# Turning the modulation rows and splitting x inside the first stage, and moving four modulation rows into the projection

## The chip, the cores and the metric

The kernel runs on one core of a Trainium2 chip. The metric is the device time of one execution in microseconds (us). Engines are named as in the profile: PE (TensorE matmul), PEld (its weight load), DVE (VectorE), ACT (ScalarE), POOL (GpSimd), SP (SyncE, which only issues transfers here). A name with q (SPq, ACTq, POOLq) is that engine's own queue of issued instructions.

## The reference, cut to what matters

One transformer layer over x of 2048 tokens by 1024 channels in fp32. Only the part ahead of attention is touched:

```python
mod = silu(c) @ w_ada + b_ada             # c: [1, 1024], w_ada: [1024, 6 * 1024]
sh_a, sc_a, gt_a, sh_f, sc_f, gt_f = split(mod, 6)
h = rms_norm(x, g_pre_attn) * (1 + sc_a) + sh_a
proj = h @ w_in                           # [2048, 1024] @ [1024, 3080]
# ... two attention head groups, output projection
x = x + gt_a * rms_norm(mixed, g_post_attn)
h = rms_norm(x, g_pre_ffn) * (1 + sc_f) + sh_f
# ... mixture of experts
x = x + gt_f * rms_norm(y, g_post_ffn)
```

So sh_a and sc_a are needed before the projection, and the other four sixths of the modulation only after attention.

## The kernel before, in words

Stages follow each other; each is a block in which every engine has its own instruction list, with semaphores between them, and a block ends when all engines are done. Three stages matter.

**modulate.** w_ada (25 MB) comes in 12 pieces of 512 columns (2 MB each) through a ring of two buffers, issued by SP with a broadcast piece of b_ada behind each. For the products (L248) silu(c) stands widened to 128 equal columns (`mod_cwide`) as stationary operand, so that each of the 12 products leaves its 512 values on all 128 partitions: 8 matmuls of 128x512 in fp32, which the trace records as 16. DVE adds the bias and finishes the row (L299 to L310). The first four pieces are shift and scale of the attention norm; they are turned to columns by PE in 16 transposes of 128x128 (L258), each followed by a DVE copy of one column. ACT squares x (L217), DVE normalises it (L326), and from piece 4 on PE turns four 128x512 chunks of x behind each piece's product (L238); ACT (L225) and DVE (L335) take turns in writing gain*x+shift into `hT`. Four finished rows are stored to DRAM at the end.

**split.** ACT writes `h_hi`, the fp32r rounding of hT (L351), and DVE `h_lo`, the rest (L357), in 8 pieces of 128x2048.

**project.** SP loads the 8 forget columns of w_in with zeros beside them; ACT and DVE split them into high and low part; PE makes four forget products (chunks of 512 tokens, 24 matmuls each: hi*hi, lo*hi, hi*lo over 8 k-tiles). Then come 8 units of weights (4 "diff", 4 "fox"), each of 12 chunks n: four of q, four of k, four of v; in diff units PE also rotates each of the q and k chunks (L495, one fp32 matmul of 128x512), in all units it turns the v chunks (L506). `acc` has four banks in turn, and PE starts chunk n once chunk n-4 has been copied out. DVE makes the log-sigmoid and running sum of the forget logits in six steps for each of the four chunks (L610 to L621), with Exp and Ln of each by ACT in between (L543, L545); PE's first unit waits for the last chunk to have left its bank:

```python
if n == 0:
    pe.wait_ge(s["forget_dve"], 2 + FSTEPS * (CH - 1))
```

In each kind the first three units run in a hardware loop (`Fori`) and the fourth is written out. After the last unit the block ends and attention begins with its loads.

## Time and profile before

| | us |
|---|---|
| median of 3 runs (3347.53 to 3348.93) | 3348.29 |
| the profiled execution | 3349.52 |
| its span, first to last instruction | 3347.6 |
| PE busy in the span | 2919.6 (87%) |
| mean granted TensorE clock | 0.938 of 2.4 GHz |

1.9 us of the profiled execution lie outside its span. Times in the rows count from the span's start. A row of instructions gives its start, its duration, engine, line, what it writes and reads, how many it merges, and in square brackets how long the engine had been idle and what ended that.

### The profile page before, as it was taken

How to read it: one execution, taken by the hardware profiler on the slowest of the kernel's cores; microseconds unless marked ns; L12 is line 12 of the kernel's file. 1: busy time of each engine (PE TensorE's matmuls, PEld its weight loads, DVE VectorE, ACT ScalarE, POOL GpSimd, SP SyncE). 2: the span in 40 equal slices, each digit the busy share in tenths (PEclk: the TensorE clock that was granted, in tenths of full speed). 3: DMA queues.
4: the chain of work that ended last, by engine and by line, in shares of the span. 5: the costliest groups of instructions: out<-in, count | busy, mean ns of one | idle time of the engine just before them, and what ended most of it. 6: DMA issues, size and time to landing. Idle time of an engine off the chain costs nothing. (4 is left out here: it accounts for less than half of the span.)

```text
span 3347.6 us, 43156 instructions
## 1 busy us (share of the span) xinstructions
PE 2919.6 (87%) x13535; PEld 2036.5 (61%) x13537; DVE 1212.5 (36%) x2830; ACT 914.6 (27%) x1637; POOL 209.7 (6%) x299
## 2 busy tenths in 40 slices
PE   5779999996999999999978994898989798899990
PEld 2457778884777789889867873443444344444440
DVE  2433231111897866756644555000000000000007
ACT  2321121111666654444443430000001000011104
POOL 0011110000000000000000000010101010011011
PEclk9989999997999999999989995998999899999995
DMA  8412223325333322322023324556564555644527
GB/s 293 170 64 97 92 88 107 105 100 158 90 100 93 84 71 85 85 76 81 25 72 112 111 84 175 227 202 249 200 236 179 227 227 234 238 161 177 199 83 301
DMA packets 128817, 481.78 MB, mean 144 GB/s; under 512 B 18236, under 2 KB 34652, under 8 KB 115104
## 3 DMA queue, kind: packets, MB, share of 16 engines
q1 hardware_dynamic: 105392, 389.57, 33.1%
q0 software_dynamic: 21168, 81.96, 6.7%
q10 hardware_dynamic: 2112, 8.39, 0.6%
q8 instruction: 82, 1.34, 0.2%
q14 instruction: 63, 0.52, 0.1%
HBM read 388.03 MB, written 91.83 MB: 143 GB/s over the span
## 5 line engine op out<-in xcount | busy, mean ns | idle before, releaser
L421 PE MATMUL prj_acc<-h_hi,prj_w_hi 128*128 128x512 f32 x800 | 329.4, 412 | 40.6 <-DVE prj_w_lo L598 30.3
L1614 PE MATMUL ex_yp<-ex_weights,ex_hidT 128*128 x752 | 358.0, 632 | 1.7 <-DVE ex_hidT L1683 1.7
L1590 PE MATMUL ex_gp<-ex_weights,ex_xT 128*128 x752 | 333.1, 596 | 1.8 <-ACT ex_xT L1648 1.8
L1597 PE MATMUL ex_up<-ex_weights,ex_xT 128*128 x752 | 330.5, 592 | 0.0
L421 PE MATMUL prj_acc<-h_hi,prj_w_lo 128*128 128x512 f32 x800 | 313.7, 392 | 0.0
L421 PE MATMUL prj_acc<-h_lo,prj_w_hi 128*128 128x512 f32 x800 | 313.2, 391 | 0.0
L880 PEld LDWEIGHTS fox_value<-unit_v,fox_probT 128*128 128x128 f32 x2176 | 271.7, 193 | 16.3 <-ACT fox_probT L910 6.1
L880 PE MATMUL fox_value<-unit_v,fox_probT 128*128 128x64 f32 x2176 | 276.8, 271 | 3.0 <-ACT fox_probT L910 2.6
L1614 PEld LDWEIGHTS ex_yp<-ex_weights,ex_hidT 128*128 128x128 f32 x752 | 150.9, 207 | 176.7 <-issue 176.7
L1590 PEld LDWEIGHTS ex_gp<-ex_weights,ex_xT 128*128 128x128 f32 x752 | 143.7, 191 | 182.9 <-issue 182.9
L1597 PEld LDWEIGHTS ex_up<-ex_weights,ex_xT 128*128 128x128 f32 x752 | 139.8, 191 | 157.8 <-issue 157.8
L1688 DVE COPY ex_y<-ex_yp 128x512 f32<-128x512 f32 x47 | 32.5, 692 | 474.3 <-PE ex_yp L1614 474.3
L421 PEld LDWEIGHTS prj_acc<-h_hi,prj_w_hi 128*128 128x128 f32 x800 | 151.4, 189 | 79.7 <-DVE prj_w_lo L598 30.6
L1648 ACT ACTIVATE ex_xT<-ex_ext 128x512 f32<-128x512 f32 x96 | 53.9, 596 | 500.7 <-PE ex_ext L1572 500.7
L900 ACT ACTIVATE fox_prob<-fox_prob,fox_low 128x128 f32<-128x128 f32 (+15 forms) x128 | 153.6, 1200 | 115.1 <-DVE fox_low L945 114.9
L846 PE MATMUL diff_score<-unit_k_both,unit_q_hi 128*128 128x512 f32 (+2 forms) x320 | 146.1, 457 | 38.5 <-DMA unit_v<-v_d 31.1
L900 ACT ACTIVATE diff_prob<-diff_prob,diff_low 128x128 f32<-128x128 f32 (+15 forms) x128 | 153.9, 1202 | 82.8 <-DVE diff_prob L949 81.3
L421 PEld LDWEIGHTS prj_acc<-h_lo,prj_w_hi 128*128 128x128 f32 x800 | 151.5, 189 | 37.7 <-issue 7.7
L421 PEld LDWEIGHTS prj_acc<-h_hi,prj_w_lo 128*128 128x128 f32 x800 | 151.3, 189 | 32.7
L869 PE MATMUL fox_tposed<-consts_sb,fox_prob 128*128 128x128 f32 x1088 | 163.9, 275 | 0.1
L880 PE MATMUL diff_value<-unit_v,diff_probT 128*128 128x128 f32 x1088 | 153.2, 283 | 7.2 <-ACT diff_probT L910 7.2
L945 DVE CUSTOM_DVE_ANT_0 fox_prob<-fox_score,unit_negf,fox_low 128x512 f32<-128x512 f32 (+3 forms) x192 | 124.8, 650 | 88.7 <-PE fox_score L847 51.0
(260 smaller groups left out, 4186.1 us busy)
## 6 DMA issues: line engine op xcount, KB each, us to landing
ex_weights<-in_w_gate SPq DMA_DIRECT2D x32, 2048.0 KB, 12.8
ex_weights<-in_w_up SPq DMA_DIRECT2D x32, 2048.0 KB, 18.2
ex_weights<-in_w_down SPq DMA_DIRECT2D x32, 2048.0 KB, 8.8
mod_w_ada<-in_w_ada SPq DMA_DIRECT2D x12, 2048.0 KB, 7.8
prj_w_raw<-in_w_in POOLq DMA_DIRECT2D x24, 512.0 KB, 4.6
unit_q_hi<-q_hi_d SPq DMA_DIRECT2D x32, 384.0 KB, 4.7
unit_q_lo<-q_lo_d SPq DMA_DIRECT2D x32, 384.0 KB, 5.1
mod_xs<-in_x ACTq DMA_DIRECT2D x4, 2048.0 KB, 11.8
```

The source lines that it names most:

```text
L421: mm = pe.matmul(bank, a_[:, k, :], b_[:, k, rhs_cols], start=(k == 0 and a_ is w_hi[w] and b_ is h_hi), stop=(k == KT - 1 and a_ is w_lo[w]))
L846: pe.matmul(sp_[n % SCORE_BANKS][:, 0:wide], q_hi[b][m][:, rows], k_both[b][m][:, cols], start=True, stop=False)
L869: mm = pe.transpose(tp_[g % TURN_BANKS][:, (k % TPB) * P:(k % TPB + 1) * P], prob[ring(i, m)][:, k * P:(k + 1) * P], t.ident)
L880: mm = pe.matmul(o, probT[n % 3][:, k, :], v[b][:, k * P + cols.start:k * P + cols.stop], start=(k == 0), stop=(k == i))
L900: act.activation(prob[r][:, 0:(i + 1) * P], prob[r][:, 0:(i + 1) * P], ACT.Exp, scale=-1.0, bias=low[:, r, chunks(i) - 1:chunks(i)], accum ...
L945: ins = dve.tensor_tensor_reduce(out=prob[r][:, c * BANK:c * BANK + wd], in0=sp_[n % SCORE_BANKS][:, 0:wd], in1=negf[m][:, c * BANK:c * BA ...
L1590: mm = pe.matmul(gp[:, :], xT[:, k, :], weight(slot, W_GATE, F, k, 0, F), start=(k == 0), stop=(k == KT - 1))
L1597: mm = pe.matmul(up[:, :], xT[:, k, :], weight(slot, W_UP, F, k, 0, F), start=(k == 0), stop=(k == KT - 1))
L1614: mm = pe.matmul(yp[h][:, :], hidT[:, k, :], weight(slot, W_DOWN, D, k, h * BANK, BANK), start=(k == 0), stop=(k == FT - 1))
L1648: act.activation(xT[:, h * TPB:(h + 1) * TPB, :], xtp[h][:, :].rearrange("p (b n) -> p b n", n=P), ACT.Copy).then_inc(s["x_copied"], 1)
L1688: dve.tensor_copy(y[:, BANK:], yp[1][:, :]).then_inc(s["y_copied_v"], 1)
```

## The change

In modulate:

- c, g_pre_attn and the two thirds of b_ada that are needed are loaded as rows and turned by one PE transpose; the lambda rows and small loads go through ACT's queue, and x's first three quarters behind them once silu(c) is made.
- Only 2048 columns of w_ada are taken, in 8 pieces of 256 columns (1 MB). silu(c) is no longer widened: one column of 8 k-tiles is stationary, so a product is a single row of 256 values. DVE copies it, and PE turns it by two matmuls of one column (`turn_row`).
- The two w_ada buffers lie in the space of x's last quarter, which is loaded when all 8 products are done.
- x is normalised in quarters, the first three between the pieces. After all columns are made, PE turns 32 chunks of 128x512, ACT writes each from PSUM into one of three `full` tiles with gain and shift, and h_hi and h_lo are made from that tile at once (every fourth h_hi by ACT). hT and the stage split are gone.
- The forget weights are loaded in this stage, once the squares are done.

In project:

- The forget steps: bias, minus-abs and min for all four chunks first, then all Exp, then all Ln (with the 1 added inside), then difference and scan. PE's first unit waits only for the bank of each chunk.
- The other 4096 columns of w_ada come in 16 pieces of 256 columns, issued by POOL, one in two chunks of the fox units. DVE multiplies and adds the 8 k-tiles (`sum_piece`, 8 instructions of 128x256); PE adds up the partitions with one fp32 matmul of 128x256 against ones, three chunks later; DVE copies one row of it (`copy_row`), SP stores it. In the last unit DVE finishes all four rows in two instructions of 4x1024.
- The fox units are written out instead of looped.

```diff
+        xs = [p.sb(f"xs{i}", [P, TPB, D]) for i in range(NG)]
+        w_ada = [xs[EARLY][:, 2 * i:2 * i + 2, :].rearrange("p a (b n) -> p (a b) n", n=WC) for i in range(2)]
...
+                for n in range(NW):
+                    if n >= 2:
+                        sp.wait_ge(s_mod, n - 1)
+                    sp.dma_start(w_ada[n % 2], a["w_ada"][0, :, n * WC:(n + 1) * WC].rearrange("(k p) n -> p k n", p=P)).then_inc(s_w[n % 2], 16)
+                sp.wait_ge(s_mod, NW)
+                load_x(sp, EARLY)
...
+                def fill(g):
+                    act.wait_ge(s_xt, g + 1)
+                    if g >= NF:
+                        act.wait_ge(s_lo, g - NF + 1)
+                    k = g % KT
+                    act.activation(full[g % NF][:, :], xtp[g % NX][:, :], ACT.Identity,
+                                   scale=t.attn_gain[:, k:k + 1], bias=t.attn_shift[:, k:k + 1]).then_inc(s_full, 1)
+                    if by_act(g):
+                        act.activation(chunk(t.h_hi, g), full[g % NF][:, :], ACT.Copy).then_inc(s_hia, 1)
...
+                act.activation(t.cact[:, :], cols[:, 3 * KT:4 * KT], ACT.Silu).then_inc(s_cact, 1)
+                for g in range(EARLY):
+                    load_x(act, g)
...
+                act.wait_ge(s_col, 3)
+                for g in range(NCH):
+                    if g == KT:
+                        square(EARLY)
+                    fill(g)
...
+                    for k in range(KT):
+                        mm = pe.matmul(modp[n % 2][:, :], t.cact[:, k:k + 1], w_ada[n % 2][:, k, :], start=(k == 0), stop=(k == KT - 1))
...
+                    dve.tensor_copy(mod_row[n % 2], modp[n % 2][:, :]).then_inc(s_mrow, 1)
+                    if n in NORMAL_AT:
+                        normalise(NORMAL_AT.index(n))
...
+                for g in range(NCH):
+                    if g == KT + 4:
+                        normalise(EARLY)
+                    hi_part(g)
+                    if g:
+                        lo_part(g - 1)
...
-                            pe.wait_ge(s["forget_dve"], 2 + FSTEPS * (CH - 1))
+                        if n < CH:
+                            pe.wait_ge(s["forget_biased"], n + 1)
...
+                        q = piece_at(kind, u, n, late=3)
+                        if q is not None:
+                            pe.matmul(modp[:, :], add_up[:, :], part_sum[q % 2], start=True, stop=True).then_inc(s["piece_product"], 1)
...
+                    for k in range(KT):
+                        if k == 0:
+                            ins = dve.tensor_scalar(part_sum[q % 2], piece[q % 2][:, k, :], t.cact[:, k:k + 1], None, ALU.mult)
+                        else:
+                            ins = dve.scalar_tensor_tensor(out=part_sum[q % 2], in0=piece[q % 2][:, k, :], scalar=t.cact[:, k:k + 1],
+                                                           in1=part_sum[q % 2], op0=ALU.mult, op1=ALU.add)
...
+                        q = piece_at(kind, u, n, late=4)
+                        if q is not None:
+                            copy_row(q)
+                        q = piece_at(kind, u, n)
+                        if q is not None:
+                            sum_piece(q)
...
+                        if final_step(kind, u, n, NPROJ - 2):
+                            finish_rows()
```

`piece_at(kind, u, n, late)` gives piece q when fox chunk 12u + n is chunk 2q + 1 + late. `xs` has NG = 4 quarters, EARLY is 3, NCH is 32, NF is 3 tiles, KT is 8, and NORMAL_AT is (3, 5, 6).

## Rows read from the trace of the kernel before

**Rows 1.** Windows: each engine's busy time, granted clock, DMA share and GB/s.

```profile
0.00:33.00 33.00, 0.00 (x0) 0.01 (x1) 4.42 (x21) 4.46 (x7) 0.20 (x4) 1.00 0.90 320
76.00:152.00 76.00, 71.54 (x259) 38.85 (x258) 32.33 (x50) 12.40 (x16) 0.00 (x0) 0.98 0.60 214
152.00:174.00 22.00, 0.00 (x0) 0.00 (x0) 18.58 (x11) 14.55 (x9) 0.00 (x0) 0.60 0.00 1
206.00:216.00 10.00, 0.41 (x2) 0.00 (x0) 6.67 (x9) 5.99 (x7) 0.00 (x0) 0.75 0.01 2
224.00:794.00 570.00, 563.78 (x2474) 453.07 (x2472) 134.36 (x182) 95.70 (x150) 60.04 (x53) 1.00 0.27 93
```

**Rows 2.** Timeline of the modulation products' matmuls.

```profile
33.46 8.81 PE L248 MATMUL mod_modp<-mod_w_ada,mod_cwide 128*128 128x512 f32 x16 [33.46 <-DVE mod_cwide L292]
...
98.01 8.83 PE L248 MATMUL mod_modp<-mod_w_ada,mod_cwide 128*128 128x512 f32 x16 [4.13 <-DMA mod_b_ada<-in_b_ada]
...
108.43 7.03 PE L248 MATMUL mod_modp<-mod_w_ada,mod_cwide 128*128 128x512 f32 x16
```

**Rows 3.** Issues by line, with median us to landing; then windows with GB/s last.

```profile
mod_w_ada<-in_w_ada SPq DMA_DIRECT2D x12, 2048.0 KB, 7.8
prj_w_raw<-in_w_in POOLq DMA_DIRECT2D x24, 512.0 KB, 4.6
mod_xs<-in_x ACTq DMA_DIRECT2D x4, 2048.0 KB, 11.8
...
36.00:39.00 3.00, 3.00 (x7) 1.29 (x6) 0.00 (x0) 2.84 (x6) 0.00 (x0) 1.00 1.02 416
```

**Rows 4.** Groups by line, 33 to 174 us: busy, mean ns, idle before.

```profile
L357 DVE TENSOR_TENSOR h_lo<-hT,h_hi 128x2048 fp32r<-128x2048 f32 x8 | 17.7, 2289 | 3.1 <-ACT h_hi L351 3.1
L217 ACT ACTIVATE mod_squares<-mod_xs 128x1024 f32<-128x1024 f32 x15 | 15.8, 1057 | 0.7
L225 ACT ACTIVATE hT<-mod_xtp,attn_shift,attn_gain 128x512 f32<-128x512 f32 x16 | 12.4, 778 | 87.6 <-PE mod_xtp L238 86.9
L326 DVE TENSOR_SCALAR mod_xs<-mod_xs,mod_rstd 128x1024 f32<-128x1024 f32 x16 | 10.7, 746 | 0.0
L303 DVE COPY mod_tmprow<-mod_summed 128x512 f32<-128x512 f32 x2 | 0.9, 428 | 0.1
```

**Rows 5.** The same view, 220 to 740 us.

```profile
L627 DVE TENSOR_TENSOR prj_lo<-prj_full,prj_hi 128x512 fp32r<-128x512 f32 x32 | 22.0, 687 | 18.4 <-ACT prj_hi L578 18.4
L662 DVE COPY prj_full<-prj_tposed 128x512 f32<-128x512 f32 x28 | 19.3, 691 | 87.6 <-PE prj_tposed L506 87.6
L578 ACT ACTIVATE prj_hi<-prj_full 128x512 fp32r<-128x512 f32 x32 | 20.0, 624 | 0.0
```

**Rows 6.** Timelines of ACT, DVE and PE from the weights' landing on.

```profile
179.65 1.06 ACT L538 ACTIVATE prj_w_hi<-prj_w_raw 128x1024 fp32r<-128x1024 f32 x1 [11.18 <-DMA prj_w_raw<-in_w_in]
180.74 1.22 DVE L598 TENSOR_TENSOR prj_w_lo<-prj_w_raw,prj_w_hi 128x1024 fp32r<-128x1024 f32 x1 [6.73 <-ACT prj_w_hi L538]
182.02 0.79 PE L421 MATMUL prj_acc<-h_hi,prj_w_hi 128*128 128x512 f32 x1 [30.35 <-DVE prj_w_lo L598]
```

**Rows 7.** Timelines of PE, DVE and ACT around the first unit.

```profile
206.03 0.39 PE L421 MATMUL prj_acc<-h_hi,prj_w_lo 128*128 128x512 f32 x1
...
216.39 0.79 PE L421 MATMUL prj_acc<-h_hi,prj_w_hi 128*128 128x512 f32 x1 [9.98 <-DVE prj_z L610]
...
224.51 0.60 ACT L566 ACTIVATE prj_raw<-prj_acc 128x512 f32<-128x512 f32 x1 [5.05 <-PE prj_acc L421]
```

**Rows 8.** ACT's timeline in a diff unit (rotated chunks), then at the fox units' ends.

```profile
249.00 0.60 ACT L566 ACTIVATE prj_raw<-prj_acc 128x512 f32<-128x512 f32 x1 [4.27 <-PE prj_acc L421]
255.34 0.60 ACT L566 ACTIVATE prj_raw<-prj_acc 128x512 f32<-128x512 f32 x1 [5.22 <-PE prj_acc L421]
...
585.43 0.60 ACT L566 ACTIVATE prj_raw<-prj_acc 128x512 f32<-128x512 f32 x1 [5.33 <-PE prj_acc L421]
592.71 0.60 ACT L570 ACTIVATE prj_hi<-prj_acc 128x512 fp32r<-128x512 f32 x1 [5.74 <-PE prj_acc L421]
...
721.47 0.60 ACT L566 ACTIVATE prj_raw<-prj_acc 128x512 f32<-128x512 f32 x1 [5.33 <-PE prj_acc L421]
728.37 0.60 ACT L570 ACTIVATE prj_hi<-prj_acc 128x512 fp32r<-128x512 f32 x1 [5.36 <-PE prj_acc L421]
```

**Rows 9.** DVE's timeline in the last fox unit.

```profile
734.44 0.69 DVE L652 SCALAR_TENSOR_TENSOR prj_lo<-prj_acc,prj_hi 128x512 fp32r<-128x512 f32 x1 [4.75 <-ACT prj_hi L570]
739.88 0.69 DVE L652 SCALAR_TENSOR_TENSOR prj_lo<-prj_acc,prj_hi 128x512 fp32r<-128x512 f32 x1 [4.75 <-ACT prj_hi L570]
```

**Rows 10.** Timeline at the projection's end.

```profile
790.53 0.69 DVE L662 COPY prj_full<-prj_tposed 128x512 f32<-128x512 f32 x1 [0.21 <-PE prj_tposed L506]
793.94 1.20 SPq L682 DMA_DIRECT2D unit_q_hi<-q_hi_d  x2
```

More of the change, by code:

```diff
@@ L207, in _, with square @@
-                act.wait_ge(s_small, 16 * NSMALL)
-                act.activation(cact[:, :], ccol[:, :], ACT.Silu).then_inc(s_cact, 1)
+                def square(tg):
+                    act.wait_ge(s_x[tg], 16)
+                    for j in range(TPB):
+                        i = tg * TPB + j
+                        if i:
+                            act.wait_ge(s_sq, i)
+                        act.activation(squares, xs[tg][:, j, :], ACT.Square, accum_out=ssq[:, i:i + 1]).then_inc(s_sq, 1)
+                    act.wait_ge(s_sq, TPB * tg + TPB)
+                    cols = slice(tg * TPB, (tg + 1) * TPB)
+                    act.activation(std[:, cols], ssq[:, cols], ACT.Sqrt, scale=1.0 / D, bias=t.eps[:, :]).then_inc(s_std, 1)
@@ L228, in _ @@
+                for tg in range(EARLY):
+                    square(tg)
+                act.wait_ge(s_col, 3)
[3 more added lines that the diff above has]
+                    fill(g)
             @block.tensor
@@ new lines, in turn_x, with turn_row @@
+                    if g >= NX:
+                        pe.wait_ge(s_full, g - NX + 1)
+                    for j in range(TPB):
+                        mm = pe.transpose(xtp[g % NX][:, j * P:(j + 1) * P], xs[tg][:, j, k * P:(k + 1) * P], t.ident)
+                    mm.then_inc(s_xt, 1)
+                def turn_row(n):
+                    pe.wait_ge(s_mrow, n + 1)
+                    for j in range(2):
+                        mm = pe.matmul(colp[:, 2 * n + j:2 * n + j + 1], mod_row[n % 2][:, j * P:(j + 1) * P], onerow[:, 0:1],
+                                       start=True, stop=True)
+                    mm.then_inc(s_mcol, 1)
@@ L245, in _ @@
+                pe.wait_ge(s_consts, 16)
+                pe.wait_ge(s_rows, 48)
+                pe.transpose(smallp, small, t.ident).then_inc(s_rowt, 1)
+                pe.wait_ge(s_cact, 1)
+                for n in range(NW):
+                    pe.wait_ge(s_w[n % 2], 16 * (n // 2 + 1))
                     if n >= 2:
-                        pe.wait_ge(s_sum, n - 1)
+                        pe.wait_ge(s_mrow, n - 1)
                     for k in range(KT):
-                        mm = pe.matmul(modp[n % 2][:, :], cwide[:, k, :], w_ada[n % RING][:, k, :],
-                                       start=(k == 0), stop=(k == KT - 1))
+                        mm = pe.matmul(modp[n % 2][:, :], t.cact[:, k:k + 1], w_ada[n % 2][:, k, :], start=(k == 0), stop=(k == KT - 1))
@@ L267, in _ @@
+                turn_row(NW - 1)
+                pe.wait_ge(s_lam, 4)
+                pe.matmul(lamp, onerow, lamone[:, :], start=True, stop=True).then_inc(s_lamb, 1)
+                for g in range(NCH):
+                    turn_x(g)
             @block.vector
```

442 lines of the change are left out of this document (223 added, 219 removed).

## The prediction

> **What bounds the kernel now.** I read the page first: PE is busy 87% of the span, so what the change can win is time in which PE has nothing that counts. The windows say where that is [rows 1]. For the first 33 us PE does nothing; from 33 to 152 us it works, but on the products of w_ada, of which two thirds are not needed before attention; from 152 to 174 us it is still (the split); then it waits for the forget weights until 182.02 [rows 6]; and from 206.4 to 216.4 it waits for DVE [rows 7]. From 224 to 794 us PE is busy 563.8 of 570 us at the full clock, with DVE at 134 us [rows 1]: there only PE's own work counts. So I take the change as three sums: when PE makes its first forget product, the pause behind the four of them, and what the projection gains in work.
>
> **When PE starts the forget products: now 182.0 us.** I lay out the new first stage by its own waits.
>
> *Start.* Three small row loads, one transpose, a copy and the Silu precede the first product; the first w_ada piece is issued about 2.6 us in and needs about 5.2 us. The landing price: a 2 MB piece lands in 7.8 us, and the DMA engines move 416 GB/s when full [rows 3], so 2.1 MB take 5.0 us and 2.7 us are fixed; 1 MB takes 2.7 + 2.5 = 5.2. The bounds are 4.6 (512 KB from POOL's queue) and 7.8. First product: about 8 us.
>
> In a sentence of its own: the Trainium skill ("DMA: Bandwidth & Descriptors", section Bandwidth) lists 6.15 us for 1 MB; with it each pair of pieces below would take 1 us more and the sum 3 us less gain.
>
> *Product.* 16 recorded matmuls of 512 columns take 7.03 us, and 8.81 to 8.83 when PE comes from idleness [rows 2]; half the columns: 3.5 us, and 1.8 more after a long pause. That one stationary column is as fast as 128 no row shows; the bounds are 3.5 and, should the clock stay at its lower level, 7.0. I take 3.5, since the recorded time goes with the columns moved.
>
> *Pieces beside x.* ACT issues three quarters of x (6.3 MB) at about 7 us, when the second piece is half in. From about 4.6 us the engines carry pieces 0 to 2 and this x, 9.4 MB, at 400 GB/s: 24 us, so piece 2 lands at about 29 (it shares to the end; x landed in 11.8 us at the median beside w_ada against 7.8 alone [rows 3]). It is computed by 35 (the long pause makes it 5.3), piece 3 by 38.5. From there the ring of two sets the pace: a load starts when the product two before is done, so a pair takes load plus product, 5.2 + 3.5 = 8.7 us. Pieces 5 and 7 are done at 47 and 56. PE's pauses within a pair are 1.7 us. ACT's squares of three quarters (12 of 1.06 + 0.19, in all 15 us [rows 4]) and DVE's three normalisations (4 of 0.75 each) fit between. With the last copy, the two one-column matmuls and three small DVE steps the columns stand at 57.6.
>
> *The 32 chunks.* ACT per four chunks: 4 x 0.778 and one rounding of 0.624 [rows 4, 5], with 0.04 us between instructions 3.9 us. DVE per four: 4 differences of 0.687 [rows 5] (512 of L357's 2048 would be 0.57 to 0.69 [rows 4]) and 3 copies from SBUF to SBUF, 0.43 by L303 [rows 4]: 4.3 us. If a copy into fp32r goes at the pace of a copy from PSUM, 0.691 [rows 5], it is 5.1. I take 4.3: both operands lie in SBUF as with L303. DVE is the limit: 8 x 4.3 = 34.5 us, bound above 41. PE's four transposes per chunk and its four banks hide behind it.
>
> In the way of it: at chunk 8 ACT squares the last quarter (4 x 1.25 + 0.3 = 5.3 us); its load, issued at 56, has landed at 64, just before. DVE has about 2 us of work left then, so 3.8 us are lost with the next fill. At chunk 12 DVE normalises (3.3 us), all lost, since DVE is the limit. First fill and last difference: 0.9. End of the stage: 57.6 + 34.5 + 3.8 + 3.3 + 0.9 = 100.1.
>
> *Into the projection.* The forget weights landed long ago. Barrier 0.5, high part, low part and start 2.4 (179.65 to 182.02 [rows 6]): PE starts at 103. Gain **79.0 us**.
>
> **The pause behind them.** PE's last forget matmul ends at 206.4; its first chunk starts at 216.4 and comes out at 224.5, 8.1 us for what takes 5.44 warm [rows 7, 9]. Now PE waits only for each bank's bias step. DVE comes to these at the same place as before, behind two weight splits, and has three banks free before PE ends its fourth. Chunk 0 then comes out at 206.4 + 5.4 = 211.8 on the old clock of the trace: gain **12.7 us**. The rest of the forget chain (4 Exp, 4 Ln, 4 differences and scans, by one table load each instead of eight) ends about 12 us after PE's last forget matmul; behind it wait ACT's copy of chunk 0 (free after the Lns, 6 us), POOL's first cosine product and, on POOL's queue, the load of weights 2, needed 43 us later. PE's four banks give it four chunks, 21 us, before it needs the first one back. No cost; without that cover it would be up to 12.
>
> **The projection.** One more fp32 matmul of 128x256 sixteen times. A rotation of 128x512 lengthens a chunk from 5.44 to 6.34 us [rows 8, 9], 0.90; half is 0.45 to 0.50: **+7.7 us** for 16. DVE: eight instructions of 128x256, by half of 0.43 to 0.69 plus a link, 3.5 us per piece, and a row copy of 0.3. A piece falls every two chunks (10.9 us), in which DVE is idle 2 x 4.75 [rows 9]; where a weight split of 1.2 us comes too, the next difference is late by some tenths, and three banks cover 16 us. POOL's piece load can stand behind its wait for a weight split at n = 4 and 8; it then lands some 8 us behind the split, DVE waits 2 to 3 us for it, and the banks cover that. Cost 0. Written-out fox units: a looped unit passes to the next in 7.28 us, the written-out one in 6.90 [rows 8]: **-0.8** for two. End: `finish_rows` puts two instructions of 1.2 us between v copies 2 and 3, and the row store follows the last v store: the next stage's first load, now 3.4 us behind copy 3 [rows 10], comes **+2.7** later.
>
> **Sum.** -79.0 - 12.7 + 7.7 - 0.8 + 2.7 = -82.1. The profiled execution took 3349.5, so 3267.4; it was 1.2 above the median of the runs, so I forecast **3267 us**, 2.4% less.
>
> **Rivals.**
>
> 1. *PE stays at its lower clock level through the row products.* For it: between pieces PE is idle, and rows 2 show a restart at half pace after 4.13 us of idleness. Against it: pauses of 1.7 us are shorter. Then a product takes 7 us and PE itself sets the pace: pieces 1 to 7 from about 20 us on, 7 us each with a wait for piece 2, end at 71 instead of 56: 3282. Beside it, from the Trainium skill ("TensorE: Matmul & The Clock Gate", section Why this matters for your kernels): thin products with a load wait in each tile keep falling back to the slow clock; rows 2 agree for the 4.13 us pause, and no row shows one of 1.7. Chance 0.15.
>
> 2. *The 32 chunks go slower than either engine's sum.* Three full tiles couple ACT and DVE, and ACT's extra rounding in every fourth chunk leaves DVE waiting; or the copies cost 0.69. Then 5.1 to 5.5 us per four, 41 to 44 us in all: 3274 to 3277. Chance 0.2.
>
> 3. *The transfers overlap better.* If x does not hold up pieces 1 and 2, the pieces end near 50, and PE may reach the projection with its clock up (2.6 us): 3258. Against it: 14.7 MB at 416 GB/s are 35 us alone, and the ring leaves gaps. Chance 0.12.
>
> 4. *The other side: the fox units take it all back.* DVE is an in-order engine, and a piece's sum stands before the next difference, which frees PE's bank. PE loses nothing until DVE's work and waits per two chunks pass 10.9 us; the kernel is slower only if each piece then costs PE more than 82/16 = 5.1 us, that is, if a piece occupies DVE some 14 us: four times the 3.5 worked out, or a load landing 20 us late. Rows 9 and 3 speak against both. It would give 3355. Chance 0.02.
>
> The rest, 0.51, is the forecast, with its own range 3260 to 3274.
>
> **How the numbers follow.** The two ends of the unknown costs, product 3.5 or 7.0, chunk four 4.3 or 5.5, landing 4.6 or 7.8 (-1.5 to +7 over three pairs), give 3253 to about 3287. Cases 1 to 3 lie inside. Faster by over 0.2% (6.7 us, about what a measurement of this kernel can tell from no change): all cases but the fourth and a small remainder, 0.96; within 0.2%: 0.02; slower: 0.02.
>
> **What would show it.** First forget product at about 103 us; last w_ada product of the first stage at about 56 with recorded matmuls of 0.21 us spacing (rival 1: 0.43); ACT's fills 1.08 us apart with a hole of 4 us at chunk 8; no idle PE between forget products and chunk 0; fox chunks at 5.44 with 0.45 to 0.5 more in every second; next stage 2.7 us later against the last v copy. Wrong would be: fills over 1.3 us apart, PE idle in the fox units, or a first stage ending past 120 us.

## The result and the profile after

The changed kernel takes 3299.9 us (median of 4 runs, 3291.8 to 3304.0) against 3348.4 of the kernel before on the same chip: ratio 0.9853, 95% interval 0.9833 to 0.9872. It is faster by 1.5%, not by the 2.4% forecast. The profiled execution took 3300.9 with a span of 3298.9 us; before, 3349.5 and 3347.6.

The windows of the profile after, cut at this kernel's own events: last w_ada product of the first stage, last chunk, first forget product, first projected chunk out, last chunk out, first expert product, first weighing in combine. The columns are those of [rows 1].

```profile
21.00:61.00 40.00, 33.97 (x139) 13.21 (x139) 11.10 (x22) 13.94 (x26) 0.00 (x0) 0.83 0.63 213
61.00:103.00 42.00, 24.65 (x138) 18.42 (x137) 31.10 (x65) 32.62 (x49) 0.00 (x0) 0.79 0.19 63
107.00:137.00 30.00, 30.00 (x121) 24.52 (x122) 10.77 (x16) 9.06 (x12) 3.04 (x4) 0.90 0.31 105
137.00:712.00 575.00, 569.34 (x2499) 458.34 (x2498) 203.75 (x332) 95.32 (x150) 77.48 (x75) 1.00 0.36 122
2009.20:3226.00 1216.80, 1084.07 (x2820) 515.90 (x2820) 97.40 (x141) 110.23 (x189) 114.88 (x196) 0.95 0.52 197
```

The same window of the kernel before, the expert stage, which the change does not touch:

```profile
2079.80:3274.50 1194.70, 1081.15 (x2820) 514.50 (x2820) 97.36 (x141) 109.81 (x189) 114.77 (x196) 0.95 0.52 200
```

Two things stand out. From 107 to 137 us PE is busy all the time, where it was idle for 10 us before [rows 7]. And the expert stage, with the same 2820 PE instructions in both kernels, takes 22 us longer in the changed one.

I follow the lead of the changed kernel over the one before from event to event; each line adds what the stretch before it gave or cost.

| up to | predicted lead | measured lead | of the stretch, predicted / measured |
|---|---|---|---|
| first forget product (182.0, 106.8) | 79.0 | 75.2 | 79.0 / 75.2 |
| first projected chunk out (224.5, 137.3) | 91.7 | 87.3 | 12.7 / 12.0 |
| last projected chunk out (789.2, 712.1) | 84.8 | 77.1 | -6.9 / -10.1 |
| first attention score (809.5, 735.1) | 82.1 | 74.4 | -2.7 / -2.7 |
| first expert product (2079.8, 2009.2) | 82.1 | 70.6 | 0 / -3.8 |
| first weighing in combine (3274.5, 3226.0) | 82.1 | 48.5 | 0 / -22.0 |
| end of the span (3347.6, 3298.9) | 82.1 | 48.7 | 0 / 0.2 |

So a quarter of the missing 33.4 us lies in the stages that I worked out, and two thirds in a stage that I had not costed at all.

**The first stage.** PE's timeline of the row products:

```profile
11.51 6.46 PE L269 MATMUL mod_modp<-mod_xs,cact 128*1 128x256 f32 x16 [5.19 <-DMA mod_xs<-in_w_ada]
21.61 6.53 PE L269 MATMUL mod_modp<-mod_xs,cact 128*1 128x256 f32 x16 [3.64 <-DMA mod_xs<-in_w_ada]
...
32.79 6.06 PE L269 MATMUL mod_modp<-mod_xs,cact 128*1 128x256 f32 x16 [4.12 <-DMA mod_xs<-in_w_ada]
...
39.32 3.61 PE L269 MATMUL mod_modp<-mod_xs,cact 128*1 128x256 f32 x16
...
44.03 3.61 PE L269 MATMUL mod_modp<-mod_xs,cact 128*1 128x256 f32 x16 [0.57 <-DMA mod_xs<-in_w_ada]
...
52.95 3.61 PE L269 MATMUL mod_modp<-mod_xs,cact 128*1 128x256 f32 x16 [0.55 <-DMA mod_xs<-in_w_ada]
...
57.20 3.61 PE L269 MATMUL mod_modp<-mod_xs,cact 128*1 128x256 f32 x16
```

The first three products each begin after 3.6 to 5.2 us of idleness and take 6.1 to 6.5 us; the five behind them, with pauses of at most 0.6 us, take 3.61. The transfers of this stage, with the median from issue to landing last:

```profile
mod_xs<-in_w_ada SPq DMA_DIRECT2D x8, 1024.0 KB, 6.4
mod_xs<-in_x ACTq DMA_DIRECT2D x3, 2048.0 KB, 18.2
mod_xs<-in_x SPq DMA_DIRECT2D x1, 2048.0 KB, 8.3
```

The 6.4 us is a median over two kinds of piece. The four pieces issued by 28.2 us, beside each other or beside x, took 7.5 to 18.7 us from issue to landing; the four behind them, which have the DMA engines to themselves, took 5.1 to 5.3. The rows of the products show the second kind: the product that began at 44.03 ended at 47.64, which let the load into its buffer start, and the next product out of that buffer began at 52.95. What all queues moved over the first 62 us, in slices of 1.55 us:

```profile
GB/s 0 202 155 203 305 353 374 398 412 404 409 407 412 394 411 384 409 371 322 297 361 44 15 0 0 42 314 319 115 357 217 114 355 207 188 380 108 0 0 18
```

ACT's fills begin at 62.85 and the last is out at 102.67; ACT and PE then go into the projection:

```profile
62.85 2.12 ACT L211 ACTIVATE mod_full<-mod_xtp,attn_shift,attn_gain 128x512 f32<-128x512 f32 x3 [25.81 <-DVE attn_gain L341]
...
84.16 0.78 ACT L211 ACTIVATE mod_full<-mod_xtp,attn_shift,attn_gain 128x512 f32<-128x512 f32 x1 [2.62 <-DVE h_lo L303]
...
101.89 0.78 ACT L211 ACTIVATE mod_full<-mod_xtp,attn_shift,attn_gain 128x512 f32<-128x512 f32 x1 [0.16 <-DVE h_lo L303]
...
104.36 1.06 ACT L587 ACTIVATE prj_w_hi<-w_raw 128x1024 fp32r<-128x1024 f32 x1 [1.02 <-PEq L172]
```

The last four groups of four are 4.20 us apart (84.16, 88.36, 92.56, 96.75, 100.95).

**The fox units.** A chunk with a product of a piece comes out 5.89 us after the one before, one without 5.44 to 5.45, as forecast. But one chunk in each of three units takes 7.79. DVE's timeline there, then PE's, then PE's waits over all fox units (waiter and releaser, us in total, times, longest):

```profile
493.41 0.69 DVE L743 COPY prj_full<-prj_tposed 128x512 f32<-128x512 f32 x1 [5.23 <-PE prj_tposed L547]
494.02 0.40 DVE L695 COPY prj_rsin<-prj_modp 1x256 f32<-1x256 f32 x1
```

```profile
494.57 0.67 PE L573 MATMUL prj_modp<-prj_rsin,prj_add_up 128*128 128x256 f32 x2 [1.19 <-DVE prj_rsin L695]
```

```profile
PE prj_modp L573 <- DVE prj_rsin L695: 3.6, 3, 1.2
```

PE's previous product had ended by 481.6 us, and DVE had stood idle for 5.23 us with the sum in PSUM, since the row's copy is behind a v copy in its program; the v copy waits for PE's turn of v, and PE's next product waits for the row's copy.

**The end of the projection.** The last v stores, the row store and the next stage's first load on SP's queue (issue, us, what):

```profile
713.22 3.36 SPq L512 DMA_DIRECT2D v_d<-prj_full  x2
716.62 0.33 SPq L500 DMA_DIRECT2D mod_rows_d<-prj_cos  x1
719.20 1.20 SPq L774 DMA_DIRECT2D unit_q_hi<-q_hi_d  x2
```

It comes 7.1 us behind the last chunk instead of 4.75, and the first score 23.0 behind it instead of 20.3: the 2.7 of the forecast.

**The expert stage.** PE's wait for gathered tokens, before and after:

```profile
PE ex_ext L1572 <- DMA ex_xg<-h_d,ex_ids_now: 94.1, 22, 6.0
```

```profile
PE ex_ext L1664 <- DMA ex_xg<-h_d,ex_ids_now: 113.0, 28, 5.9
```

And the stage's transfers, before and after:

```profile
ex_weights<-in_w_gate SPq DMA_DIRECT2D x30, 2048.0 KB, 12.8
ex_weights<-in_w_down SPq DMA_DIRECT2D x30, 2048.0 KB, 8.7
...
ex_xg<-h_d,ex_ids_now POOLq DMA_INDIRECT x48, 9.4
```

```profile
ex_weights<-in_w_gate SPq DMA_DIRECT2D x30, 2048.0 KB, 13.4
ex_weights<-in_w_down SPq DMA_DIRECT2D x30, 2048.0 KB, 9.3
...
ex_xg<-h_d,ex_ids_now POOLq DMA_INDIRECT x48, 11.8
```

The loads of weights and the gathers of the stage are slower, though there are as many and of the same size. Token blocks with all their weights at hand take 22.0 us in both traces; it is the blocks that wait for weights or tokens that grow, as the nineteenth, 22.0 us before and 26.1 after.

### The profile page after: what moved, and what is told of

Its sections match the earlier page's. It is cut to its first block and busy times, and to the rows that moved or that the text cites. A ratio compares the mean times of both kernels' runs of the same rounds, so it can differ in the third digit from the quotient of the medians.

```text
span 3298.9 us, 43026 instructions
## 1 busy us (share of the span) xinstructions
PE 2886.6 (88%) x13521; PEld 2023.1 (61%) x13522; DVE 1261.7 (38%) x2974; ACT 909.4 (28%) x1650; POOL 226.3 (7%) x320
## 3 DMA queue, kind: packets, MB, share of 16 engines
q8 instruction: 86, 1.41, 0.2%
## 5 line engine op out<-in xcount | busy, mean ns | idle before, releaser
L1664 PE MATMUL ex_ext<-consts_sb,ex_xg 128*128 128x128 f32 x384 | 69.2, 338 | 121.3 <-DMA ex_xg<-h_d,ex_ids_now 121.3
## 6 DMA issues: line engine op xcount, KB each, us to landing
ex_weights<-in_w_up SPq DMA_DIRECT2D x32, 2048.0 KB, 18.7
```

The costliest lines, as they stand in the source:

```text
L1664: mm = pe.transpose(xtp[h][:, j * P:(j + 1) * P], xg[:, h * TPB + j::KT], t.ident)
```

## The experiments

What slows a stage whose code is unchanged? The expectations of the first four runs name three theories: A, the 32 bytes of `cact` move every SBUF tile behind them; B, the 16 KB of `mods_d` move the DRAM tensors behind them; C, neither, but when things meet or what was issued earlier. All later runs go by D (what POOL issued), F (timing) and G (the program's length), as their expectations say. "Expert stage" is always from the first expert product to the first weighing of combine in the profiled execution. The runs were made on several chips, on which the kernel before took 3347.2 to 3355.5 us at the median; each ratio is against the kernel before on the same chip.

### The changed kernel again

No edit.

> The changed kernel once more, beside the others on one chip. Both theories: 3292 to 3304 us, about 48 us under before, of which the traces show 71 us ahead of the expert stage and 22 us lost inside it, although its instructions are the same. It shows whether that loss is there in every execution.

Ratio 0.988 (0.9859 to 0.9901), 3316.3 us; expert stage 1229.3. The loss is there again.

### Moved addresses in the kernel before

```diff
         t.attn_shift = p.sb("attn_shift", [P, KT])
+        t.pad = p.sb("pad", [P, KT])
```

> The kernel before, with one unused tile of 32 bytes per partition where the change keeps silu(c); every later SBUF tile moves by 32 bytes, nothing else changes. Theory A (the loss in the expert stage comes from moved SBUF addresses): 3348 + 22 = 3370 us. Theory B (it comes from moved DRAM addresses) and theory C (it comes from when transfers meet, not from addresses): 3348 us.

Ratio 0.9999 (0.9981 to 1.0017), expert stage 1200.0.

```diff
         t.row_dram = nc.dram_tensor("mod_rows_d", (len(ROWS), D), F32, kind="Internal").ap()
+        t.pad_dram = nc.dram_tensor("mods_d", (len(ROWS), D), F32, kind="Internal").ap()
```

> The kernel before, with one unused DRAM tensor of 16 KB where the change keeps the raw modulation rows; the tensors behind it (the gathered rows h2, the experts' output y, q, k and v) move by 16 KB. Theory B (DRAM addresses): 3370 us. Theories A and C: 3348 us.

Ratio 1.0007 (0.9994 to 1.002), expert stage 1206.3. A and B both fall.

### The changed kernel with the old addresses

```diff
-        t.cact = p.sb("cact", [P, KT])
...
             t.w_raw = h.sb("w_raw", [P, KT, P])
+            t.cact = h.sb("cact", [P, KT])
...
         t.v = nc.dram_tensor("v_d", (2 * UNITS * P, TB * P), F32, kind="Internal").ap()
+        t.mod_dram = nc.dram_tensor("mods_d", (len(ROWS), D), F32, kind="Internal").ap()
```

> The changed kernel, with silu(c) kept in a tile that is released with the projection and the new DRAM tensor allocated last, so that no address of attention and experts differs from the kernel before. Theories A and B: 3300 - 22 = 3278 us. Theory C: 3300 us as the changed kernel.

Ratio 0.9922 (0.9901 to 0.9943): 14 us slower than the changed kernel beside it, not faster. The expert stage took 1234.4, so A and B fall from this side too. The new loss is in the projection, 587.4 us instead of 574.8, with a fox chunk at 5.60 instead of 5.44. I took it for an effect of addresses of another kind: `cact` now stood between h_hi and h_lo and the weight tiles, so that these began at different offsets within 64 bytes. The run "a pad between" tests that by itself, below.

### The pieces issued by SP

```diff
-                            pool.dma_start(piece[q % 2], a["w_ada"][0, :, lo_col:lo_col + PW].rearrange("(k p) n -> p k n", p=P)
+                            sp.dma_start(piece[q % 2], a["w_ada"][0, :, lo_col:lo_col + PW].rearrange("(k p) n -> p k n", p=P)
...
                         cols = slice(c * BANK, (c + 1) * BANK)
+                        load_piece(kind, u, n)
                         sp.wait_ge(s["chunk_lo"], U * NQK + n + 1)
```

> The changed kernel, with the sixteen loads of w_ada pieces and the five last loads of the modulation rows issued by SP instead of POOL; nothing is left out. In the expert stage (from the first expert product to the first multiplication of combine) the changed kernel took 1216.8 and 1229.3 us in its two profiles, the kernel before 1194.8 and, with an unused tensor, 1200.0 and 1206.3. Theory D (what POOL issued in the fox units changes how its own queue serves the gathers later): the expert stage falls back to about 1203 us, the whole to about 3290. Theory G (the length and place of the program: the fox units are written out) and theory F (when the stages meet, or what the first stage issues): the expert stage stays at 1217 to 1235 us, the whole within 5 us of the changed kernel (3316 on this chip in the last comparison). The projection itself is expected unchanged within 2 us, since SP has nothing late to store at the places of the loads.

Ratio 0.9875 (0.9845 to 0.9905), expert stage 1235.3. D falls. The pieces landed in 6.3 to 6.6 us at the median instead of 8.4 to 11.1 from POOL's queue, and the projection took 574.8 us in both: their landing is hidden either way.

### The fox units written out in the kernel before

```diff
-            for kind, base in (("diff", 0), ("fox", UNITS)):
-                with eng.Fori(0, UNITS - 1) as u:
-                    body(kind, u, u + base, (kind, u + 1))
-                body(kind, UNITS - 1, UNITS - 1 + base, ("fox", 0) if kind == "diff" else None)
+            with eng.Fori(0, UNITS - 1) as u:
+                body("diff", u, u, ("diff", u + 1))
+            body("diff", UNITS - 1, UNITS - 1, ("fox", 0))
+            for u in range(UNITS):
+                body("fox", u, u + UNITS, ("fox", u + 1) if u + 1 < UNITS else None)
```

> The kernel before, with only its fox units written out instead of looped over. Theory G (program length and place): the expert stage takes 1217 to 1235 us instead of about 1200, the whole is some 25 us slower than before. Theories D and F: the expert stage as before, the whole 0 to 1 us faster (the 0.8 us at unit boundaries that the prediction gave to the loop).

Ratio 1.0105 (1.0076 to 1.0134): 34 us slower, and the expert stage at 1222.2. The projection itself was 1.0 us faster (563.7), as the prediction had it. G stands: a loop written out in one stage costs 16 to 34 us in a stage that begins 1.3 ms later (1222.2 us against 1188.6 to 1206.3 in the profiles that have the loop of before).

### More loads by POOL in the kernel before

```diff
+                        if kind == "fox" and n in (1, 3, 5, 7):
+                            pool.wait_ge(s["chunk_lo"], U * NQK + n + 1)
+                            lo_col = 2 * D + n // 2 * 2 * P
+                            pool.dma_start(extra[n // 2 % 2], a["w_ada"][0, :, lo_col:lo_col + 2 * P].rearrange("(k p) n -> p k n", p=P)
+                                           ).then_inc(s_extra, 16)
+                            pool.wait_ge(s_extra, 64 * u + 16 * (n // 2 + 1))
```

> The kernel before, with sixteen more 1 MB loads of pieces of w_ada issued by POOL in the fox units, into the rope tiles that are free by then and that nobody reads; POOL's own instructions of the fox units are written out, those of the other engines not. Theory D: the expert stage takes 1217 to 1235 us, the whole some 25 us more than before. Theories F and G: expert stage about 1200 us, the whole within 2 us of before, the loads being hidden in the projection.

Ratio 1.0000 (0.9986 to 1.0015), expert stage 1188.6, projection 564.6. Sixteen megabytes more beside the projection cost nothing, and POOL's longer program neither.

### The row's copy first

```diff
                     for n in range(NPROJ):
                         c = n % CH
+                        q = piece_at(kind, u, n, late=4)
+                        if q is not None:
+                            copy_row(q)
                         if kind == "diff" and n < NQK:
...
-                        q = piece_at(kind, u, n, late=4)
-                        if q is not None:
-                            copy_row(q)
                         q = piece_at(kind, u, n)
```

> The changed kernel, with DVE's copy of a finished modulation row at the head of its chunk instead of behind the v copy. By the trace of after the eleventh chunk of three fox units took 7.79 us where its neighbours with a product took 5.9 to 6.4, PE waiting 1.19 us at the product for that copy. If that is the cause, these three chunks fall to 6.4 us or less and the projection by about 4.2 us (1.4 times three); if the wait is for something else (the v copy's own turn), nothing changes. Either way the expert stage is free to vary by what makes it vary, so the projection is the thing to read and the whole is expected 0 to 6 us below the changed kernel.

The three chunks of 7.79 us became 6.34, PE's wait for the copy is gone from its list, and the projection took 570.5 us instead of 574.8. DVE's timeline at the same place; the copy comes 5.9 us earlier, counted from the unit's start:

```profile
486.42 0.69 DVE L746 COPY prj_full<-prj_tposed 128x512 f32<-128x512 f32 x1 [5.42 <-PE prj_tposed L547]
487.03 0.40 DVE L695 COPY prj_rsin<-prj_modp 1x256 f32<-1x256 f32 x1
492.35 0.69 DVE L746 COPY prj_full<-prj_tposed 128x512 f32<-128x512 f32 x1 [4.92 <-PE prj_tposed L547]
```

Ratio 0.9874 (0.9845 to 0.9903), 3311.1 us, 2.8 below the kernel of the pieces by SP beside it; by the totals alone that is not told from nothing, by the projection it is.

### Which engine's program it is

Written out on PE alone, and on ACT, DVE and SP alone, in the kernel before:

```diff
-        def units(eng, body):
+        def units(eng, body, out=False):
...
+                if kind == "fox" and out:
+                    for u in range(UNITS - 1):
+                        body(kind, u, u + base, (kind, u + 1))
```

> The kernel before with its first three fox units written out on PE alone; the other engines keep their loop. Writing them out on every engine had cost 34 us (ratio 1.0105), 20 us of it seen in the expert stage (1222.2 us against 1188.6 to 1206.3 in the profiles of the kernel before with the loop). Theory G-PE (what counts is where PE's program lies or how long it is: its units are by far the longest, and the trace's instruction queue q8 grew from 82 to 86 packets of 16 KB): the expert stage takes 1217 to 1235 us and the whole 25 to 35 us more than before. Theory G-others: the expert stage stays at about 1200, the whole within 3 us of before.

> The kernel before with its first three fox units written out on ACT, DVE and SP, and PE and POOL as they were. POOL's alone had cost nothing (expert stage 1188.6 us with them written out). Theory G-PE: nothing changes, expert stage about 1200 us, the whole within 3 us of before. Theory G-others: expert stage 1217 to 1235 us, the whole 25 to 35 us more.

PE alone: ratio 1.0081 (1.0063 to 1.0098), expert stage 1229.2. The others: 1.002 (1.0006 to 1.0034), expert stage 1189.5; their median is 5.6 us above before, which stays unexplained: the profiled execution, at 3347.9 us, was the fastest of its ten. The 20 us and more are PE's program. Its waits for tokens in the stage, PE written out, then the others:

```profile
PE ex_ext L1576 <- DMA ex_xg<-h_d,ex_ids_now: 125.8, 28, 6.1
```

```profile
PE ex_ext L1576 <- DMA ex_xg<-h_d,ex_ids_now: 94.1, 21, 5.9
```

### A pad between the moving tiles and the weights

```diff
+        pad = p.sb("pad", [P, KT])
         w_raw = p.sb("w_raw", [P, KT, P])
```

> The kernel before with an unused tile of 32 bytes in each partition between the tiles h_hi and h_lo and all tiles behind them, w_hi and w_lo among them; nothing else. In the run with cact moved to that place the projection took 587.4 us instead of 574.8. Theory O (the products are slower when moving and weight tiles begin at different offsets within 64 bytes): matmul of 128x512 from 389 to about 396 ns, a diff chunk from 6.3 to 6.45 us and a fox chunk from 5.44 to 5.60, the projection from 564.5 to 577 us and the whole 12 us slower. Its rival (it was something else in that kernel, such as the row tensor's place in DRAM or the order of the released group): the projection stays at 564.5 and the whole within 2 us of before. A tile of the same size ahead of h_hi had changed nothing.

Ratio 1.006 (1.0044 to 1.0077): 22 us slower, the projection at 577.2 us instead of 564.7, expert stage 1205.4. The projection has O's number; of the other 9 us, the expert stage's place at the upper end of its spread is the only part seen. What was compared is two placements, the weight tiles 32 bytes further from the moving ones or not; that the offset within 64 bytes is what counts is O's reading and was not tested by a third. PE's groups over 250 us of fox units, kernel before, then with the pad:

```profile
L421 PE MATMUL prj_acc<-h_hi,prj_w_hi 128*128 128x512 f32 x356 | 139.5, 392 | 0.1
L421 PE MATMUL prj_acc<-h_hi,prj_w_lo 128*128 128x512 f32 x356 | 138.7, 390 | 0.0
```

```profile
L422 PE MATMUL prj_acc<-h_hi,prj_w_hi 128*128 128x512 f32 x347 | 138.0, 398 | 0.2
L422 PE MATMUL prj_acc<-h_hi,prj_w_lo 128*128 128x512 f32 x347 | 137.2, 395 | 0.0
```

In 250 us there are 356 of each kind instead of 347: each product starts 6 ns later than it did.

### Shorter and longer programs of PE

The kernel before, PE's loops over all four units of each kind (`looped` is UNITS), and with one more fox unit written out (UNITS - 2 for fox):

```diff
-                with eng.Fori(0, UNITS - 1) as u:
+                with eng.Fori(0, looped) as u:
                     body(kind, u, u + base, (kind, u + 1))
+                for u in range(looped, UNITS):
+                    body(kind, u, u + base, (kind, u + 1) if u + 1 < UNITS else ("fox", 0) if kind == "diff" else None)
```

> The kernel before with PE's loops over all four units of each kind, so that its program is shorter by two units (PE's last units were written out behind the loops; what they issue is the same). Theory M (the loss grows with the length of what lies ahead of PE's expert loop): the expert stage is faster than 1188 to 1206 us, perhaps 1165 to 1185, and the whole 10 to 30 us faster than before. Theory T (a threshold or a place that the kernel before doesn't reach): expert stage 1188 to 1206, the whole within 4 us of before. Theory S (any shift of PE's later program moves the time, either way): expert stage outside 1188 to 1206, direction open.

> The kernel before with one more fox unit written out on PE (the loop covers two instead of three): half the growth that had cost 28 us. Theory M: some 14 us slower than before, expert stage 1205 to 1220 us. Theory T: either within 4 us of before or all 25 to 35 us. Theory S: no order in it, a value that doesn't lie between.

Shorter: ratio 0.9944 (0.9926 to 0.9963), expert stage 1172.2. The kernel before is 18 us faster for a loop count alone. One more: 0.9995 (0.9984 to 1.0007), expert stage 1189.6. So there is an order in it (shorter is faster), but it goes by steps, not by the length: two units off give some 20 us, one more costs nothing, two more 31 (the run with PE alone written out). Neither M nor T has it whole.

### The changed kernel with PE's units in a loop

The pieces are spread as four in each fox unit, so that PE's units are alike; DVE's and POOL's last steps come six chunks later, and the row's copy comes first; PE loops over three fox units, or over all units of each kind.

```diff
-            q, odd = divmod(u * NPROJ + n - late, 2) if kind == "fox" else (0, 0)
-            return q if odd and 0 <= q < NPIECE else None
+            m = n - late
+            return (4 * u + m // 2, m // 2 % 2) if kind == "fox" and m in (0, 2, 4, 6) else (None, None)
...
-                        q = piece_at(kind, u, n, late=3)
+                        q, b = piece_at(kind, u, n, late=2)
...
-                units(pe, body)
+                units(pe, body, looped=UNITS - 1)
```

> The changed kernel with DVE's row copy at the head of its chunk, the sixteen pieces spread as four in each of the four fox units (chunks 0, 2, 4, 6), and PE's first three fox units in a loop again, so that PE's program is about as long as that of before; nothing left out. If the length or place of PE's program is the cause of the loss, the expert stage falls from 1217 to 1235 us to 1188 to 1206 and the whole to about 3285 (3311 with the copy moved, less 26), ratio 0.979 to 0.981; if it was something else of the changed kernel, the whole stays at 3305 to 3315. The projection is expected at 570 to 571 us, as with the copy moved, the last chunk to the attention's first score 23 to 26 us.

> The same kernel with PE's loops over all four units of each kind, PE's program shorter than that of before. Theory M: faster than the one with the loops over three by 10 to 30 us. Theory T: the same within 4 us. Theory S: a difference either way, of the same size and sign as that of the kernel before with the same loops.

Looped as before: 3266.7 us, ratio 0.9757 (0.9733 to 0.9781), expert stage 1188.8. Shorter: **3246.4 us, ratio 0.9697** (0.9679 to 0.9716), expert stage 1171.7. Both beat the changed kernel, and the second is the fastest of all. The expert stage is 28 to 41 us shorter than in the changed kernel's two profiles in the one, and 45 to 58 in the other, while the projection took 571.5 and 572.5 us, about as with the copy first alone (570.5). The first of them differs from that kernel by the place of the pieces and of the last steps too, so its gain is not from one edit; the two differ from each other by PE's loops alone, and that gave 20 us. The second one's window, its wait for tokens and its transfers in the stage:

```profile
1999.80:3171.50 1171.70, 1071.95 (x2820) 512.40 (x2820) 97.38 (x141) 109.86 (x189) 114.90 (x196) 0.96 0.52 204
```

```profile
PE ex_ext L1672 <- DMA ex_xg<-h_d,ex_ids_now: 80.1, 16, 5.8
```

```profile
ex_weights<-in_w_gate SPq DMA_DIRECT2D x30, 2048.0 KB, 12.4
ex_weights<-in_w_down SPq DMA_DIRECT2D x30, 2048.0 KB, 8.1
...
ex_xg<-h_d,ex_ids_now POOLq DMA_INDIRECT x48, 6.8
```

### The same length elsewhere

Six hundred small products more, behind the expert stage (in combine), and ahead of everything (seventy-five behind each w_ada product from the fifth to the twelfth):

```diff
+            @block.tensor
+            def _(pe):
+                for i in range(600):
+                    pe.matmul(extra[:, :], t.ident_bf[:, :], t.ident_bf[:, 0:1], start=True, stop=True)
```

```diff
+                    if n >= 4:
+                        for i in range(600 // (NP - 4)):
+                            pe.matmul(colp[:, 1, 0:1], t.ident_bf[:, :], t.ident_bf[:, 0:1], start=True, stop=True)
```

> The kernel before with 600 one-column bf16 products more on PE in the combine stage, where PE has nothing else to do, into a result that nobody reads. PE's program is as much longer as with the fox units written out (6752 instructions against 6749; 6150 before), but what is longer lies behind the expert loop. Theory P (place: what lies ahead of the expert loop): expert stage 1188 to 1206 us and the whole within 4 us of before, the products being some 40 us beside combine's 73. Theory L (length of the whole): expert stage 1217 to 1235 us, the whole some 25 us more. Theory W (the written-out units themselves): as P.

> The kernel before with 600 one-column bf16 products more on PE in the first stage, thirty behind each of the last eight w_ada products and their turns... in all the products from the fifth on (50 or 75 each, 600 in all), into a part of a bank that nobody reads. The first stage may grow by a few us for them; the expert stage is what is read. Theory P and theory L: expert stage 1217 to 1235 us. Theory W: expert stage 1188 to 1206 us.

Behind: ratio 1.0071 (1.0043 to 1.0099), expert stage 1221.9. Ahead: 1.0076 (1.0049 to 1.0102), expert stage 1222.3 (and the first stage 11 us longer). The first is the telling one: instructions that PE carries out only when its last expert product is done slow the stage down beforehand. (They begin at 3298.9 us, so 131 of the 600 fall into the last 3.5 us of the window, in which PE has no expert product left; they don't lengthen it by 27 us.) Windows of that run, the expert stage and combine; the products take 13 us of combine's 73.6:

```profile
2080.50:3302.40 1221.90, 1088.63 (x2951) 519.58 (x2952) 97.27 (x141) 110.06 (x189) 114.91 (x196) 0.94 0.52 196
3302.40:3376.00 73.60, 13.21 (x475) 12.88 (x472) 60.99 (x64) 41.12 (x65) 5.41 (x11) 0.50 0.83 331
```

So P and W fall and L stands: the length of PE's whole program, in all three places where it was changed, and whether PE carries out the same matmuls as before or some more whose result nobody reads.

### All of them by the length of PE's program

The third part of a profile's page counts the packets of each queue; q8 brings 16 KB packets of instructions. Its count stayed at 82 where only other engines' programs grew, and moved where PE's did; it is good to about one packet, since the kernel with the copy first has PE's program of the changed one and counts 85 for its 86:

| packets of q8 | kernels | expert stage, us |
|---|---|---|
| 76, 77 | changed, all looped; before, all looped | 1171.7, 1172.2 |
| 82 | before; SBUF pad; DRAM pad; POOL's loads; others written out; pad between; changed, looped | 1194.8, 1200.0, 1206.3, 1188.6, 1189.5, 1205.4, 1188.8 |
| 84 | before, one more unit | 1189.6 |
| 85 to 87 | changed (twice); old addresses; pieces by SP; copy first; before written out; PE written out; longer behind; longer ahead | 1216.8, 1229.3; 1234.4; 1235.3; 1235.3; 1222.2; 1229.2; 1221.9; 1222.3 |

The groups don't overlap, but for that of 84, which lies within that of 82, and all nineteen profiled executions, on several chips, fall into it. The rows of the page, for the changed kernel and for the shortest:

```profile
q8 instruction: 86, 1.41, 0.2%
q14 instruction: 72, 0.59, 0.1%
```

```profile
q8 instruction: 76, 1.25, 0.2%
q14 instruction: 72, 0.59, 0.1%
```

**What stays open** is the way from the one to the other. Within the expert stage q8 brings one or two packets in every kernel, so hardly anything is fetched there. The Trainium skill ("Runtime: NRT & Kernel Launch", section Instruction fetch mechanics) says that an engine's instruction memory is refilled in 16 KiB blocks and that a branch out of it waits for a fetch; the trace agrees with the size (86 packets, 1.41 MB), and by the one or two packets the second half is not what happens in this stage. What the profiles show is only that the transfers themselves are slower: most of the stage's 11520 weight packets of 16 KB take 611 ns in every kernel, but their mean is 671 to 672 ns in the two shortest programs, 683 to 690 in those of the middle and 695 to 699 in the long ones, all of it in the slowest quarter. Where program, tensors or descriptors lie in the device's memory would fit, since code that is not reached before the stage ends counts too. That was not tested: the one run that moved DRAM tensors by themselves did so by 16 KB (ratio 1.0007, expert stage 1206.3, the longest with 82 packets), and none moved program or descriptors.

## Why the prediction was wrong

**The step that failed is the sum.** It was drawn at the end of the projection, and "The profiled execution took 3349.5, so 3267.4" carried the 82.1 us through 2.5 ms of later stages at full size. 22.0 of the missing 33.4 us were lost there, in the expert stage, to a part of the change that the prediction had booked as a gain: "Written-out fox units: -0.8". The 0.8 was right where it was looked for (the kernel before with only that edit: projection 1.0 us shorter) and the same edit costs 31 us on PE alone and 34 on all engines, by the medians of the kernel before with it. That no rival had it is the second half of the error: all four rivals end inside the first 800 us. The range of 3253 to 3287 had been made of unknown costs in those stages alone.

With PE's fox units in a loop, the pieces spread alike and the copy first the change comes to a ratio of 0.9757, the forecast's 0.9755. Part of that is luck: this kernel's lead at the first expert product was 76.9 us, not 82.1, and its expert stage happened to be 6.0 us shorter than in the profile before, within the spread of kernels with that length of program.

**The fox units: -6.9 predicted, -10.1 measured.** "Cost 0" for DVE's side was wrong in one place. I had compared DVE's work with its idle time, and that was right (3.9 us per piece against 3.5 worked out, and PE waited for none of DVE's differences). But an order inside an in-order engine is not a matter of load: the row's copy stood behind a v copy that waits for PE, and PE waited for the copy. It cost 1.4 us three times; with the copy first, 4.3 us came back. The product itself was 0.45, within the 0.45 to 0.50.

**The first forget product: 103 predicted, 106.8 measured.** The terms of it:

- Landing of a 1 MB piece with nothing beside it: 5.2 taken, 5.1 to 5.3 measured. The 6.15 us of the Trainium skill ("DMA: Bandwidth & Descriptors", section Bandwidth), which I weighed and did not take, lies above these; the measurement decides.
- The pieces beside each other and x are the term that was too small. Piece 0 took 9.0 us from issue to landing beside piece 1, so that the first product began at 11.5 instead of 8; silu(c) had been ready at 6.9. From 4.6 to 12 us the engines moved 321 GB/s and from there to 32 us 386, where I had put 400, and piece 2 landed at 32.75 instead of 29. The first three products took 6.1 to 6.5 us each instead of 3.5 to 5.3. Together the last product ended at 60.8, not 56.
- The pairs behind them: 8.9 us for 8.7, and the product 3.61 for 3.5. One stationary column is within 3% as fast as 128. Rival 1 would have had 7 us for each: it holds for the first three, which come after 3.6 to 5.2 us of idleness, and not for the five behind, where PE paused 0.6 us at most.
- The 32 chunks: 4.20 us per four for 4.3, and 41.2 us from the first fill to the last difference for 42.5. Rival 2 did not come; rival 3, a quicker first stage, neither.

**The pause behind the forget products** went as forecast: 12.0 for 12.7, PE busy without a gap from 107 to 137 us. **The end of the projection**: 2.7 for 2.7.

**Attention and merge** cost 3.8 us that no step had. The diff attention took 409.1 us, before 403.3; kernels with before's code ranged from 403.1 to 407.6 and the changed one's relatives from 404.6 to 409.1, fox attention and merge 865.0 for 867.0. What this is I can't tell from the spread.

Rival 4, a fox stage that takes it all back, had the right idea of where the fox units can lose, and the wrong size; the one that would have mattered, a cost that a stage imposes on another without a wait between them, was not on the list.

## What to carry to other kernels

A sum that ends in one stage is a claim about all later stages, and where they are bound by transfers it needs a row of its own and a wider range. Before a loop is written out on PE, or a last pass peeled off, count PE's program: here four or five packets of 16 KB more of instructions cost 24 to 34 us, two more nothing, and five less gave 18, against 1 us that the loop's boundaries cost. And in an in-order engine ask of each new instruction not only whether there is time for it, but what it stands behind and who waits for it.

## What the runs showed of the hardware

- **The length of PE's program** changes how fast transfers go in a stage that fetches one or two packets of instructions: expert stage 1172 us at 76 and 77 packets in the whole run, 1189 to 1206 at 82 and 84, 1217 to 1235 at 85 to 87; it is so even where the added instructions come behind the stage. The cause is open.
- **The distance of a product's two operands in SBUF**: with an unused tile of 32 bytes put between the moving and the stationary tiles a matmul of 128x512 in fp32r takes 395 ns by the trace instead of 389 to 390, and a chunk of 24 of them 5.60 instead of 5.44 us, 2.2% of a stage that only PE bounds. A pad ahead of both tiles changed nothing. Other distances were not tried.
- **A row product** (one stationary column, 256 moving) costs 3.61 us for 16 matmuls, within 3% the same per moved column as with 128 stationary columns (7.03 for twice the columns [rows 2]); after 3.6 to 5.2 us of idleness it took 6.1 to 6.5.
